# First mixer of a two-layer transformer block: sums of 22 modulation weight tiles taken off TensorE, on VectorE and GpSimd

## What was changed

In sets 1, 2 and 3 the sum over rows is turned round. Instead of a matmul per tile, each tile is multiplied by its per-partition column of `silu(c)` and added, elementwise over 128 x 2048, into the first tile of the set, its home. One group of 4 matmuls against ones (`mod_sum`) then sums the home tile over the partitions. Tiles 2 to 7 of set 1 and all of set 2 are summed by VectorE, with one scalar_tensor_tensor a tile; all of set 3 by GpSimd, with a tensor_scalar and a tensor_tensor a tile. A slot other than a home's comes free by VectorE's or GpSimd's signal. `mod_turn` 1 moves behind the first two scores, `mod_turn` 2 into the third turn of the attention, `mod_turn` 3 behind the norm after `wout`. The value products, the rotation of q and the squares' sums are reordered.

```diff
+SUMMED = {1: range(2, TPW * 2), 2: range(TPW * 2), 3: range(TPW * 2)}
+SUM_HOME = {which: (f"mod{which}", ks[0]) for which, ks in SUMMED.items()}
...
# GpSimd, ahead of the gathers
+            for k in SUMMED[3]:
+                slot, fills, _ = TILE_AT[PLACE["mod3", k]]
+                e.wait_ge(S[f"landed{slot}"], 16 * fills)
+                w = ring[slot][:]
+                ch(g.tensor_scalar(w, w, scol[:, k, 0:1], None, ALU.mult))
+                if k:
+                    e.wait_ge(S["pool_summed"], k)
+                    ch(g.tensor_tensor(home, home, w, ALU.add))
+                e.nop().then_inc(S["pool_summed"], 1)
...
# TensorE
+            def mod_sum(which):
+                if SUMMED[which][0] == 0:
+                    e.wait_ge(S["mod_taken"], which)
+                if which == 3:
+                    e.wait_ge(S["pool_summed"], TPW * 2)
+                else:
+                    e.wait_ge(S["summed"], SUM_AT[f"mod{which}", SUMMED[which][-1]] + 1)
+                w = ring[TILE_AT[PLACE[SUM_HOME[which]]][0]][:].rearrange("p (g n) -> p g n", g=QUARTERS)
+                for g in range(QUARTERS):
+                    ins = mm(PS[g * MODW:(g + 1) * MODW, 3, :], ones[:, 0:1].broadcast_to([P, MODW]), w[:, g, :],
+                             start=SUMMED[which][0] == 0, stop=True)
+                ins.then_inc(S["ring_used"], 1)
...
-            mod_tile(1, 2)
-            mod_tile(1, 3)
...
-            mod_tile(1, 4)
-            mod_tile(1, 5)
...
-            mod_tile(1, 6)
-            mod_tile(1, 7)
+            mod_sum(1)
...
-            for k in range(3):
-                mod_tile(2, k)
...
-            mod_row(2, 3)
...
             for j in range(PAIRS):
                 turn(j)
                 if j + 2 < PAIRS:
                     scores(j + 2)
-                mod_tile(3, 2 * j)
-                mod_tile(3, 2 * j + 1)
+                if j == 1:
+                    mod_sum(2)
+                if j == 2:
+                    mod_turn(2)
                 values(j)
...
-            mod_turn(3)
             linear("wout", 5, mix, NT)
             turn_rows(0, y_rows, 7)
+            mod_sum(3)
...
             norm(0, NT)
+            mod_turn(3)
             norm_spread(0, NT)
...
# VectorE: a call behind each of 14 steps of the attention
+            def add_tile(which, k):
+                slot, fills, _ = TILE_AT[PLACE[f"mod{which}", k]]
+                e.wait_ge(S[f"landed{slot}"], 16 * fills)
+                home = ring[TILE_AT[PLACE[SUM_HOME[which]]][0]][:]
+                if (f"mod{which}", k) == SUM_HOME[which]:
+                    ts(home, home, scol[:, k, 0:1], None, ALU.mult).then_inc(S["summed"], 1)
+                    return
+                e.wait_ge(S["summed"], SUM_AT[f"mod{which}", k])
+                stt(home, ring[slot][:], scol[:, k, 0:1], home, ALU.mult, ALU.add).then_inc(S["summed"], 1)
```

More of the change, by code:

```diff
@@ L79 @@
 PLACE = {tile: n for n, tile in enumerate(STREAM)}
-USED = EARLY + mods(3) + row("wout", "wq0") + LATE
+SUMMED = {1: range(2, TPW * 2), 2: range(TPW * 2), 3: range(TPW * 2)}
+SUMS = [(f"mod{which}", k) for which in (1, 2) for k in SUMMED[which]]
+SUM_AT = {tile: n for n, tile in enumerate(SUMS)}
+SUM_HOME = {which: (f"mod{which}", ks[0]) for which, ks in SUMMED.items()}
+USED = mods(0) + [("kv", 0), ("q1r", 0), ("q0", 0)] + mods(1)[:2] + [("p", 0), ("p", 1), SUM_HOME[1], SUM_HOME[2]] \
+    + row("wout") + [SUM_HOME[3]] + row("wq0") + LATE
 USED_AT = {tile: n for n, tile in enumerate(USED)}
+RELEASED = mods(0) + [("kv", 0), ("q1r", 0), ("q0", 0)] + mods(1)[:2] + mods(1)[3:4] + [("p", 0), ("p", 1)] + mods(1)[4:] \
+    + [SUM_HOME[1]] + mods(2)[1:] + [SUM_HOME[2]] + mods(3)[1:AHEAD] + row("wout") + mods(3)[AHEAD:] + [SUM_HOME[3]] + row("wq0") + LATE
+RELEASED_AT = {tile: n for n, tile in enumerate(RELEASED)}
 BESIDE = {"wq1": 1, "mod6": 1 + TPW}
@@ L116, in take @@
         used[slot] = (when, user)
-        count[slot, user[0]] = fills = count.get((slot, user[0]), 0) + 1
+        count[slot, user[0] == "combined"] = fills = count.get((slot, user[0] == "combined"), 0) + 1
         return slot, fills, before
@@ L129, in plan @@
             slots = [*range(SLOTS), *(() if layer else range(SLOTS + CIN_TILES - SPARE, SLOTS + CIN_TILES))]
-            used_at = USED_AT[STREAM[n]]
-            at_tiles.append(take(slots, ("ring_used", used_at + 1), used_at + layer * NT))
+            tile_ = STREAM[n]
+            if tile_ in USED_AT:
+                user = ("ring_used", USED_AT[tile_] + 1)
+            elif tile_ in SUM_AT:
+                user = ("summed", SUM_AT[tile_] + 1)
+            else:
+                user = ("pool_summed", tile_[1] + 1)
+            at_tiles.append(take(slots, user, RELEASED_AT[tile_] + layer * NT))
         n = last + 1
@@ L458, in _ @@
                 g.tensor_copy(x[:, 2 * k:2 * k + 2, :], xa[:, 2 * k:2 * k + 2, T + HALO:T + HALO + NT]).then_inc(S["own_copied"], 1)
+            e.wait_ge(S["silu"], 1)
+            home = ring[TILE_AT[PLACE[SUM_HOME[3]]][0]][:]
+            for k in SUMMED[3]:
[7 more added lines that the diff above has]
+                e.nop().then_inc(S["pool_summed"], 1)
             for layer in range(LAYERS):
@@ L512, in mod_tile, with mod_row @@
                 ins.then_inc(S["ring_used"], 1)
-            def mod_row(which, first=0):
-                for k in range(first, TPW * MOD_SETS[which][1]):
+            def mod_row(which):
+                for k in range(TPW * MOD_SETS[which][1]):
                     mod_tile(which, k)
+            def mod_sum(which):
[3 more added lines that the diff above has]
+                    e.wait_ge(S["pool_summed"], TPW * 2)
+                else:
+                    e.wait_ge(S["summed"], SUM_AT[f"mod{which}", SUMMED[which][-1]] + 1)
[4 more added lines that the diff above has]
+                ins.then_inc(S["ring_used"], 1)
             def mod_turn(which):
@@ L657, in _, with v_product @@
             ins.then_inc(S["q_out"], 1)
-            mod_tile(1, 6)
-            mod_tile(1, 7)
+            mod_sum(1)
             e.wait_ge(S["pooled"], 1)
             mm(PS[0:ROPE, 0, 0:T], rconst("rot"), kr[0:ROPE, T:KV], start=True, stop=True).then_inc(S["kr_rot"], 1)
-            for kc in range(KB):
+            def v_product(kc):
                 e.wait_ge(S["kn_copied"], kc + 1)
@@ L668, in _ @@
                 ins.then_inc(S["v_out"], 1)
-            mod_turn(1)
+            v_product(0)
+            e.wait_ge(S["q_copied"], 1)
+            mm(PS[0:ROPE, 1, :], rconst("rot"), qr[0:ROPE, :, :], start=True, stop=True).then_inc(S["q_rot"], 1)
+            v_product(1)
+            e.wait_ge(S["kn_copied"], PAIRS)
             e.wait_ge(S["kr_roped"], 1)
@@ L676, in _ @@
                skip_group_check=True).then_inc(S["k_ss"], 1)
-            e.wait_ge(S["q_copied"], 1)
-            mm(PS[0:ROPE, 1, :], rconst("rot"), qr[0:ROPE, :, :], start=True, stop=True).then_inc(S["q_rot"], 1)
-            for k in range(3):
-                mod_tile(2, k)
+            v_product(2)
+            v_product(3)
             for j in range(PAIRS):
@@ L691, in scores @@
                     e.wait_ge(S["scored"], j - 1)
+                else:
+                    e.wait_ge(S["v_taken"], j + 3)
                 mm(PS[:, 4 + j % 2, :], q_two[:, j, :], kn[:, j, :], start=True, stop=False)
+                if j == 0:
+                    e.wait_ge(S["q_roped"], 1)
                 mm(PS[:, 4 + j % 2, :], qr[0:ROPE, 2 * j:2 * j + 2, :], kr[0:ROPE, :], start=False, stop=True)
+                if j == 0:
+                    e.wait_ge(S["k_inv"], 1)
                 strip = slice(j * STRIP, (j + 1) * STRIP)
@@ L714, in values @@
                 ins.then_inc(S["valued"], 1)
-            e.wait_ge(S["q_roped"], 1)
-            e.wait_ge(S["v_taken"], KB)
-            e.wait_ge(S["k_inv"], 1)
             scores(0)
             scores(1)
-            mod_turn(2)
+            mod_turn(1)
             for j in range(PAIRS):
@@ L949, in _ @@
             for kc in range(KB):
+                if kc == 2:
+                    e.wait_ge(S["k_ss"], 1)
+                    act(k_inv, PS[:, 0, :], ACT.Sqrt, bias=eps[:], scale=1.0 / QH).then_inc(S["k_rt"], 1)
                 e.wait_ge(S["v_out"], kc + 1)
                 act(v_all[:, kc, :], PS[:, 4 + kc, :], ACT.Copy).then_inc(S["v_taken"], 1)
-            e.wait_ge(S["k_ss"], 1)
-            act(k_inv, PS[:, 0, :], ACT.Sqrt, bias=eps[:], scale=1.0 / QH).then_inc(S["k_rt"], 1)
             e.wait_ge(S["q_ss"], 1)
@@ L970, in _ @@
             key_scales(0)
+            exps(0)
             key_scales(1)
-            copy_mods(2)
-            exps(0)
             for j in range(PAIRS):
@@ L982, in _ @@
                     key_scales(j + 2)
+                if j == 1:
+                    copy_mods(2)
             act(warm[:, 1:2], eps[:], ACT.Sqrt)
@@ L988, in _ @@
             ins.then_inc(S["pool_mixed"], 1)
-            copy_mods(3)
```

(31 more changed lines are left out.)

## The program it belongs to

```python
for i in range(DEPTH):                                  # DEPTH = 2, D = 1024
    mod = (silu(c) @ mod_w[i] + mod_b[i])               # six rows of D: shift, scale, gate; shift, scale, gate
    xm = modulate(rmsnorm(x, norm_mix[i]), mod[0], mod[1])
    y = even_mixer(...) if i == 0 else short_conv_mixer(...)   # i == 0: low-rank attention and pooling, then w_out
    x = x + mod[2] * y
    xf = modulate(rmsnorm(x, norm_ffn[i]), mod[3], mod[4])
    x = x + mod[5] * peer_ffn(xf, ...)                  # scores, top 16 keys, rows of u and v gathered by index
```

## Where the time went without the edit

| | before |
|---|---|
| time, median of 3 runs | 509.71 us (508.4 to 511.22) |
| time of the profiled execution | 506.06 us |
| its span on the slowest core (core 5) | 504.3 us |
| spans of the 8 cores | 495.5 to 504.3 us |
| PE / DVE / ACT / POOL busy | 77% / 38% / 18% / 14% of the span |
| DMA | 160.32 MB, mean 318 GB/s |
| chain that ended last | PE 38%, DMA 33%, issue 19%, DVE 5% |
| mean granted TensorE clock, die 0 / die 1 | 0.711 / 0.703 of full speed |

### Its profile

One profiled execution on the slowest core, in us unless ns is written; L12 is line 12 of the kernel. 1 busy time (PEld: TensorE's weight loads), 2 busy tenths in 40 slices (PEclk: granted clock), 3 DMA queues, 4 the chain that ended last, 5 costly groups with the idle time before them and its releaser, 6 DMA issues.

```text
span 504.3 us, 5375 instructions; the slowest of 8 cores (495.5 to 504.3 us)
## 1 busy us (share of the span) xinstructions
PE 389.2 (77%) x2050; PEld 146.8 (29%) x2050; DVE 189.6 (38%) x489; ACT 91.5 (18%) x239; POOL 71.2 (14%) x95
## 2 busy tenths in 40 slices
PE   3768999999899868947687986649778357777765
PEld 1203375543245322222121221122346212222221
DVE  0324111224111021827645764230424575634434
ACT  3200110132222212012211321120013013111111
POOL 4000000000000000022332232000100323222330
PEclk9956877887858767667856578758978755555555
DMA  8999999994989999999999999999996499999994
GB/s 224 341 342 340 341 343 344 329 341 177 310 288 318 333 334 347 348 339 339 328 335 336 341 342 335 343 335 344 343 342 236 139 309 324 348 342 337 346 339 194
DMA packets 23102, 160.32 MB, mean 318 GB/s; under 512 B 2564, under 2 KB 2948, under 8 KB 4260
## 3 DMA queue, kind: packets, MB, share of 16 engines
q1 hardware_dynamic: 13428, 90.76, 53.3%
q0 software_dynamic: 9648, 69.21, 40.2%
HBM read 159.83 MB, written 0.13 MB: 317 GB/s over the span
## 4 chain that ended last, share of the span: by engine, by line
PE 38%; DMA 33%; issue 19%; DVE 5%; ACT 2%; SPq 1%; POOL 1%; ACTq 0%; POOLq 0%; DVEq 0%
DMA ring<-uv,index 28%; PE PS L511 8%; DMA ring<-mod_t 6%; PE PS L820 5%; PE PS L532 4%; PE PS L577 4%; DVE ring L1322 3%; PE PS L637 2%; PE PS L667 2%; PE PS L693 1%; PE PS L692 1%; PE PS L712 1%; PE PS L705 1%; SPq L375 1%; PE PS L594 1%
## 5 line engine op out<-in xcount | busy, mean ns | idle before, releaser
L820 PE MATMUL PS<-ring,coef 128*32 128x256 f32 (+1 forms) x392 | 86.6, 711 | 62.6 <-ACT coef L1042 32.4
L1322 DVE CUSTOM_DVE_ANT_0 ring<-ring,PS 128x1024 f32<-128x1024 f32 x66 | 80.6, 1221 | 103.3 <-DMA ring<-uv,index 87.2
L484 POOL DMA_INDIRECT ring<-uv,index x65 | 61.3, 943 | 365.0 <-PE PS L511 200.3
L511 PE MATMUL PS<-ring,scol 128*32 128x512 f32 (+1 forms) x352 | 52.8, 732 | 8.3 <-DMA ring<-mod_t 8.2
L1037 ACT ACTIVATE gelus<-dots 128x1 f32<-128x1 f32 x66 | 13.4, 203 | 175.8 <-DVE dots L1322 175.8
L820 PEld LDWEIGHTS PS<-ring,coef 128*32 128x32 f32 (+1 forms) x392 | 12.5, 138 | 105.3 <-ACT coef L1042 54.8
L807 PE MATMUL PS<-x_rows,pick_two 98*128 98x512 f32 x64 | 38.7, 709 | 3.6 <-DVE x_rows L1243 3.6
L807 PE MATMUL PS<-x_rows,pick_row 98*128 98x512 f32 x68 | 33.8, 592 | 0.0
L807 PEld LDWEIGHTS PS<-x_rows,pick_row 98*128 98x128 f32 x68 | 14.2, 259 | 41.6 <-issue 31.5
L532 PE MATMUL PS<-big,xf 128*34 128x512 f32 (+1 forms) x144 | 24.4, 546 | 1.5 <-DVE xf L1239 1.5
L807 PEld LDWEIGHTS PS<-x_rows,pick_two 98*128 98x128 f32 x64 | 16.2, 313 | 28.4 <-issue 24.3
(11 more groups left out here) (246 smaller groups left out, 386.4 us busy)
## 6 DMA issues: line engine op xcount, KB each, us to landing
ring<-mod_t SPq DMA_DIRECT2D x40, 1024.0 KB, 17.5
big<-cin_t SPq DMA_DIRECT2D x12, 1024.0 KB, 14.7
big<-mod_t SPq DMA_DIRECT2D x8, 1024.0 KB, 20.8
big<-wq_t SPq DMA_DIRECT2D x6, 1024.0 KB, 18.4
ring<-wout_t SPq DMA_DIRECT2D x4, 1024.0 KB, 10.5
ring<-cout_t SPq DMA_DIRECT2D x4, 1024.0 KB, 25.2
ring<-win_t SPq DMA_DIRECT2D x3, 1024.0 KB, 32.9
big<-xa_in SPq DMA_DIRECT2D x4, 512.0 KB, 8.0
```

The costliest lines, as they stand in the source:

```text
L484: g.indirect_dma_start(ring[slot][:], None, uv[layer], bass.IndirectOffsetOnAxis(ap=index[:, group, col:col + 1], axis=0))\
L511: ins = mm(PS[g * MODW:(g + 1) * MODW, 3, 0:n], s, w[:, i, g, :], start=c == 0, stop=c == NC - 1)
L820: ins = mm(PS[rows_ * h:rows_ * h + count, 2, 0:cols], band[:, NT - 1 - col:NT - 1 - col + count], ring[TOKEN_AT[n][0]][:, D + h * cols:D ...
L1322: v_.tensor_tensor_reduce(out=first, in0=first, in1=PS[:, b:b + 2, :].rearrange("p b t -> p (b t)"), scale=1.0, scalar=0.0, op0=ALU.mult, ...
```

## Timing with the edit

| | before | after |
|---|---|---|
| time, median | 509.05 us (4 runs, 502.27 to 511.22) | 529.75 us (4 runs, 526.55 to 532.12) |
| span of the profiled execution, slowest core | 504.3 us | 524.8 us |
| spans of the 8 cores | 495.5 to 504.3 us | 512.1 to 524.8 us |
| PE / DVE / ACT / POOL busy | 77 / 38 / 18 / 14% | 72 / 50 / 17 / 29% |
| DMA, mean | 318 GB/s | 305 GB/s |

A forecast was written before the change was run, and what follows sets the result against it. The prediction took the kernel to be bound by its weight stream, held up in the mixer by ring slots. Of 10.5 us of lost transfer it counted 8 as refilled: 509.7 - 8 = 501.7; predicted 502.0 us, 497.5 to 509.0.

The forecast's parts named there:

- the end follows the stream, not the first gather: From the mixer to about 378 us DMA is full, so only refilled transfer time is won, not earlier compute.
- the price of VectorE's passes alone: VectorE's 14 passes over 2048 elements: 2.3 us each, 33 us in all, some ahead of waiting attention steps.
- GpSimd's price: Set 3 on idle GpSimd: 1.9 us a pass, perhaps twice for two operands; 31 to 46 us, before wout's norm.
- the two engines priced one by one: Mixer: VectorE's passes 33 us, idle GpSimd's 31 to 46 us, estimated separately; first gather 12 to 18 us earlier.
- counter-case: Mixer: VectorE's passes delay its steps, or GpSimd and VectorE slow each other to twice the estimate; 513 us; slower given 0.10.
- the three sums over the partitions: Three small sums of 4 matmuls put back on TensorE in the mixer, under 2 us together.
- the refill: Mixer, slices 9 to 13: of 10.5 us of lost weight transfer, 8 us won back as slots come free earlier.

## Afterwards

### Why the prediction was wrong

**The main cause.** The change cost 20.7 us by the medians (529.75 us against 509.05; ratio 1.048) because GpSimd took about 10 us for each of set 3's eight tiles, from 113.8 to 195.7 us, and because its passes and VectorE's shut each other out for a whole instruction. VectorE's steps of the attention went from 0.29 to 5.09 us and from 0.16 to 3.79 us, its tile passes from 2.35 to 3.83 us; slots came free late, and the weight stream lost 33.8 us of transfer in the mixer where it had lost 10.9. With set 3 back on TensorE and all else of the change kept, the kernel took 502.2 us (ratio to the kernel before 1.004, 1.000 to 1.008): the cost is GpSimd's part. With GpSimd's passes replaced by memsets, which read nothing and take nearly as long (a tile every 9.4 us), the ratio fell from 1.048 to 1.020. With TensorE's sum of set 3 moved behind the key scores as well, it fell to 1.003. TensorE's lower granted clock doesn't explain the loss by itself: it was 0.50 of full speed from 115 to 139 us in the changed kernel, and as low there with set 3 back on TensorE, at 502.2 us. From 139 to 180 us, where TensorE was busy for only 22 of 41 us, it stayed at 0.50 in the changed kernel and rose to 0.61 to 0.75 with set 3 back; what that cost no run isolates.

**Right: the end follows the stream, not the first gather.** The prediction said that DMA is full from the mixer on and that only refilled or lost transfer counts. With the sum of set 3 moved late the first gather came 9 us earlier than in the changed kernel and the time did not improve (527.8 us); with set 3 back on TensorE it came 14.5 us before that of the kernel before, and no gain could be measured. The profiled span less the transfer lost in the mixer was 491 to 499 us in all seven kernels, with spans from 501 to 526 us.

**Right: the price of VectorE's passes alone.** Estimated at 2.3 us, the twelve with two tensor inputs took 2.35 us undisturbed (the other two, which only scale a home tile, 1.3 us), and together they did not push the attention back: with them and without GpSimd's passes, the attention's output was copied at 153.7 us instead of 166.8.

**Wrong: GpSimd's price.** The prediction took 1.9 us for a pass from a 98x2048 cast, "perhaps twice that for two operands", 31 to 46 us for set 3, done before the norm behind `wout`. It was not: TensorE had finished `wout` and stood waiting when GpSimd ended. The scaling took 5.4 us undisturbed, nearly three times the cast of the same width, the addition 4.5 us, the set 81.9 us from its first pass to its last. TensorE stood at the sum for 6.4 us, and for 27.8 us once VectorE was no longer held up. The Trainium skill, in "GPSIMD Engine Reference", section "Elementwise — side-by-side cycle accounting", gives 4497 ns for a tensor_tensor addition of 2048 fp32; the 4.50 us here agree. By that figure alone the additions would have been an estimated 7 x 4.5 = 31 us.

**Wrong: the two engines priced one by one.** This was the largest miss, though not the only one that made the change a loss: with the exclusion all but gone, in the run with memsets, the kernel was still 2.0% slower than before, by TensorE's wait for the slow sum. The prediction expected the first gather 12 to 18 us earlier; it came 16.9 us later, at 229.9 us. The prediction's sum had GpSimd "idle here" and its passes free, and mutual slowing stood only in its counter-case, as twice the estimate, at 513 us. The cost isn't a factor on long passes. It is a wait of up to one GpSimd instruction for each short VectorE step behind it: eight steps of 0.16 to 0.29 us became 35.5 us together (20.4 and 15.1), on the way from scores to values. The counter-case had the direction right and was 17 us short.

**Wrong, but small: the three sums over the partitions.** They were put at under 2 us together. Each group of 4 matmuls took 1.9 us, 5.8 us in all.

**Wrong: the refill.** Eight of 10.5 us were taken as won back. With GpSimd's part undone the lost transfer fell from 10.9 to 6.2 us, 4.7 us, and the time shows no gain at all (ratio 1.004). What took the 4.7 us back is not shown.

**How the parts add.** They don't. TensorE's wait at the sum cost nothing that can be measured while VectorE was held up (1.052 without it, 1.048 with it) and 1.7% once VectorE was free (1.020 against 1.003, each against the kernel before on its own chip). With GpSimd's part put alone on the kernel before, the attention was not late (164.1 us against 166.8), yet the ratio was 1.034: there SyncE waited 34.5 us for slots that GpSimd held, 20.7 us for one that the `wout` product gave up only after the attention, and TensorE 11.5 us for the sum. In the changed kernel SyncE waited for GpSimd's slots once, for 4.4 us; it waited 65.5 us for VectorE's additions and up to 21.9 us for the `wout` product. With memsets and the late sum it waited 30.6 us for GpSimd's slots, and the ratio was 1.003. So slots held for over 9 us a tile were not a loss by themselves: in the runs with a loss they came together with a later `wout` product (166.7 us or after) or with TensorE's wait at the sum. How much each of them adds was not isolated.

### What to carry to other kernels

Before giving idle GpSimd elementwise work, look at what VectorE does in the same stretch: each short step with two SBUF operands, or a scaling of a tile in SBUF, can wait for up to a whole GpSimd instruction, as the eight steps here did; so count those steps on the critical chain times the length of the GpSimd instruction. Take GpSimd's price for the very operation, not from a copy, and place whatever waits for it behind everything urgent. In a kernel bound by its weight stream, sum the transfer lost while slots are held; an earlier first gather was worth nothing by itself here.

### What the runs showed of the hardware beyond what was expected

- On GpSimd the scaling by a per-partition scalar, with one tensor input, took 5.44 us over 128x2048 and so was slower than the addition of two tensors, 4.50 us; a memset took 1.80 us and a cast of 98x2048 1.93 us.
- The exclusion works both ways: GpSimd's scaling, 5.44 us alone, took 7.26 and 7.39 us at 141.0 and 153.0 us, next to VectorE's passes over tiles.
- A GpSimd memset left two-input VectorE operations at 2.34 and 0.16 us, and still stretched the 128x128 scaling from 0.29 to 1.29 us. The Trainium skill, in the section on who interferes with whom, lists tensor_scalar among the operations that can enter a 2-port mode and contend; that fits, though no run here varied the mode.
- TensorE's clock was lower also where nothing waited for GpSimd. With set 3 back on TensorE, by stretch:

```profile
115.00:126.00 11.00, 11.00 (x30) 5.30 (x29) 10.01 (x15) 3.42 (x7) 0.00 (x0) 0.50 1.01 343
126.00:139.00 13.00, 13.00 (x50) 8.29 (x50) 4.52 (x13) 3.69 (x8) 0.00 (x0) 0.50 0.99 343
```

The granted clock was 0.50 (1.2 GHz) from 115 to 139 us, with TensorE busy throughout, where the kernel before had 0.72 and 0.81; its matmul records there are 30 and 50, against 58 and 48. In the 15 us before, 100 to 115 us, TensorE was busy throughout in both kernels, with 38 matmul records at 0.76 against 86 at 0.81. No run separates what this cost.
